# HGRN weight pairs: fourteen of sixteen row tiles through seven products, and head 0's levels ahead of the row sums

### What is the reference?

```python
def hgrn2_mix(x, S_prev, lb, w_in, norm_w, w_o):
    q, f_logit, i, z = jnp.split(x @ w_in, 4, axis=-1)
    f = lb + (1.0 - lb) * jax.nn.sigmoid(f_logit)
    k = (1.0 - lb) * jax.nn.sigmoid(-f_logit)
    q = jax.nn.silu(q.astype(f32)) * HGRN_DK ** -0.5
    ...
    def chunk_step(S, inp):
        q_c, k_c, v_c, G = inp
        ...
        A = jnp.einsum('bhtd,bhsd,bhtsd->bhts', q_c, k_c, dec)
        o = jnp.einsum('bhts,bhse->bhte', A, v_c) + jnp.einsum('bhtd,bhde->bhte', q_c * jnp.exp(G), S)
        ...
        return S, o
    ...
    o = o * lax.rsqrt(jnp.mean(o * o, axis=-1, keepdims=True) + NORM_EPS) * norm_w
    out = (o.reshape(B, T, D).astype(x.dtype) * jax.nn.silu(z)) @ w_o
    return out, S_fin
```

### What does the change do?

U becomes 7. A pair now has 7 x 7 steps in the seven products and 4 x 2 steps done directly, 57 in all. The items that are split are 896 wide, not 768, and the direct rests 256 wide, not 512. The sum S1 has no buffer of its own any more: it is written over the first half of the second raw weight tile, so S3, which reads what it overwrites, is made ahead of it, and the order is S3, S1, S2 where it was S1, S2, later S3. There are seven sets of row sums. Under head 0 the second weight split comes first, the levels stand closer together in TensorE's order, the row sums are interleaved behind them on ScalarE and VectorE and the last of them comes after all levels, and TensorE waits for all row sums ahead of product 2 of the first pair, not ahead of product 0.

```diff
-U = 6
+U = 7
...
-        S1 = sb("wS1", [P, UW])
+        S1 = raw[1][:, 0:UW]
...
                 if q == 0:
                     pe.wait_ge(s.evac, GS - 1)
-                    pe.wait_ge(s.t_lo, 2 * U)
...
                 pe.wait_ge(s.p1, q + 1)
+                if q == 0:
+                    pe.wait_ge(s.t_lo, 2 * U)
                 product(2, X, False)
...
-                at = (4, 5, 8, 11, 14) if e else (8, 10, 12, 14, 15)
-                dense(n + 2, {kt: L(m) for m, kt in enumerate(at)})
-                at = (1, 3, 6, 9, 12) if e else (2, 4, 7, 10, 13)
-                dense(n + 3, dict(zip(at, (L(5), lambda: v_by_token(e), L(6), L(7), lambda: k_by_token(e))))
-                      | {15: lambda: kv(e)})
+                tail = [L(5), lambda: v_by_token(e), L(6), L(7), lambda: k_by_token(e), lambda: kv(e)]
+                if e:
+                    dense(n + 2, dict(zip((4, 5, 8, 11, 14), map(L, range(5)))))
+                    dense(n + 3, dict(zip((1, 3, 6, 9, 12, 15), tail)))
+                else:
+                    dense(n + 2, dict(zip((8, 9, 13), map(L, range(3)))))
+                    dense(n + 3, dict(zip((0, 3, 6, 7, 9, 11, 13, 15), [L(3), L(4)] + tail)))
...
+            def weight_sum_3(q):
+                dve.wait_ge(raw_in[0], 16 * ((GS + 2 * q) // 2))
                 dve.wait_ge(raw_in[1], 16 * ((GS + 2 * q) // 2))
                 if q:
-                    dve.wait_ge(s.it_hi, ITEMS * (q - 1) + 4)
-                    dve.wait_ge(s.it_lo, ITEMS * (q - 1) + 4)
-                dve.tensor_tensor(S1[:, :], raw[1][:, 0:UW], raw[1][:, UW:2 * UW], ALU.add).then_inc(s.s1, 1)
+                    dve.wait_ge(s.it_hi, ITEMS * (q - 1) + 5)
+                    dve.wait_ge(s.it_lo, ITEMS * (q - 1) + 5)
+                else:
+                    dve.wait_ge(s.tile_ready, GS)
+                dve.tensor_tensor(S3[:, :], raw[0][:, 0:UW], S1, ALU.subtract).then_inc(s.s3, 1)
+
+            def weight_sum_1(q):
+                dve.wait_ge(s.s3, q + 1)
+                dve.tensor_tensor(S1, S1, raw[1][:, UW:2 * UW], ALU.add).then_inc(s.s1, 1)
...
             def gates_pair(e, q):
                 if q:
                     lower_first(q - 1, zs)
-                weight_sum_3(q)
                 item_lo(q, 2)
...
             def values_pair(e, q):
                 lower_first(q - 1, qr)
+                weight_sum_3(q)
+                first_q(e)
                 weight_sum_1(q)
-                first_q(e)
                 weight_sum_2(q)
                 item_lo(q, 2)
                 item_lo(q, 3)
                 take(e, 0)
                 widen(e, 0)
-                weight_sum_3(q)
                 weight_sum_4(q)
...
                 lower_second(q, zs)
                 if q < NQ - 1:
+                    weight_sum_3(q + 1)
                     weight_sum_1(q + 1)
                     weight_sum_2(q + 1)
```

ScalarE and VectorE under head 0, VectorE's part (ScalarE's follows the same order):

```diff
-                for l in range(4):
-                    take(e, l)
-                    widen(e, l)
-                    if e == 0:
-                        sums_lo(l)
-                        if l == 1:
-                            split_lo(n + 3)
+                take(e, 0)
+                widen(e, 0)
+                if e == 0:
+                    split_lo(n + 3)
+                take(e, 1)
+                widen(e, 1)
+                if e == 0:
+                    sums_lo(0)
+                take(e, 2)
+                widen(e, 2)
+                if e == 0:
+                    scaled_out(n + 2, v)
+                    sums_lo(1)
+                take(e, 3)
+                widen(e, 3)
+                if e == 0:
+                    sums_lo(2)
+                    item_lo(0, 0)
                 take(e, 4)
...
                 if e == 0:
+                    item_lo(0, 1)
+                    sums_lo(3)
+                take(e, 5)
+                widen(e, 5)
+                if e == 0:
+                    rest_lo(0, 0)
+                widen(e, 6)
+                if e < KT - 1:
                     sums_lo(4)
                     sums_lo(5)
...
-                    for j in range(U):
+                    for j in range(U - 1):
                         third_sum_lo(j)
+                    sums_lo(U - 1)
+                    third_sum_lo(U - 1)
                     chain(e)
                     scaled_out(n + 3, zs)
+                    weight_sum_3(0)
+                    weight_sum_1(0)
                     weight_sum_2(0)
```

More of the change, by code:

```diff
@@ L1403, in trunk @@
         raw, w_hi, w_lo, o = keep.raw, keep.w_hi, keep.w_lo, keep.o
-        acc, rstd, rstd2, warm = sb("acc", [P, T]), sb("rstd", [P, T]), sb("rstd2", [P, T]), sb("warm", [P, 1])
+        acc, rstd_at = sb("acc", [P, T]), nc.sbuf_base
+        rstd, rstd2, warm = sb("rstd", [P, T]), sb("rstd2", [P, T]), sb("warm", [P, 1])
         lb, oml = sb("lb", [P, KT]), sb("oml", [P, KT])
@@ L1409, in trunk @@
         vtok, ktok = sb("vtok", [P, 5, P]), sb("ktok", [P, 5, P])
+        S_at = nc.sbuf_base
         S = [sb(f"S{c}", [P, P]) for c in range(4)]
@@ L1414, in trunk @@
         W0, W1, L0, L1 = (Area(nc, f"u{n}", keep.raw_at + (2 + n) * 4 * D) for n in range(4))
-        s1_at = nc.sbuf_base
-        S1 = sb("wS1", [P, UW])
+        S1 = raw[1][:, 0:UW]
         slot = [(a.sb("it_hi", [P, UW], F32R), a.sb("it_lo", [P, UW], F32R)) for a in (W0, L0, W1)]
+        last_slot = Area(nc, "u4", L1.at)
         S2, S3 = L1.sb("wS2", [P, UW]), L1.sb("wS3", [P, UW])
-        slot.append((Area(nc, "u4", s1_at).sb("it_hi", [P, UW], F32R), Area(nc, "u5", L1.at - 4 * UW).sb("it_lo", [P, UW], F32R)))
+        slot.append((last_slot.sb("it_hi", [P, UW], F32R), last_slot.sb("it_lo", [P, UW], F32R)))
         c_hi = [a.sb("c_hi", [P, CW], F32R) for a in (W0, W1)]
@@ L1423, in trunk @@
         Tl = Area(nc, "u7", keep.lora_at).sb("Tl", [P, 2, 2, TH], F32R)
-        T42 = [Tl[:, 0:2], To[:, 0:2], To[:, 2:4], To[:, 4:6], To[:, 6:8], To[:, 9:11]]
-        T1 = [To[:, i] for i in (12, 13, 14, 15, 8, 11)]
+        Tm, Tr = sb("Tm", [P, 2, 2, TH], F32R), Area(nc, "u8", rstd_at).sb("Tr", [P, 2, TH], F32R)
+        T42 = [Tl[:, 0:2], To[:, 0:2], To[:, 2:4], To[:, 4:6], To[:, 6:8], To[:, 9:11], To[:, 12:14]]
+        T1 = [Tr, To[:, 14], To[:, 15], To[:, 8], To[:, 11], Tm[:, 0], Tm[:, 1]]
         T3_raw = [t[:, :, :].rearrange("p b v -> p (b v)")[:, TH * i:TH * i + TH] for t in (Ss, Sd) for i in range(3)]
+        T3_raw.append(Area(nc, "u9", S_at).sb("T3s", [P, TH])[:, :])
         squares = [sq, rs]
@@ L1468, in item_source @@
         def item_source(k):
-            return (raw[0][:, 0:UW], raw[0][:, UW:2 * UW], S2[:, :], S1[:, :], S3[:, :], S2[:, :], raw[1][:, UW:2 * UW])[k]
+            return (raw[0][:, 0:UW], raw[0][:, UW:2 * UW], S2[:, :], S1, S3[:, :], S2[:, :], raw[1][:, UW:2 * UW])[k]
         def weight_tile(g):
@@ L1957, in item_hi @@
                     act.wait_ge(s.tile_ready, GS - 1 if n < 2 else GS)
+                if (q, k) == (NQ - 1, ITEMS - 1):
+                    act.wait_ge(s.it_lo, n)
                 act.copy(item_slot(q, k)[0][:, :], item_source(k)).then_inc(s.it_hi, 1)
@@ L1989, in sums_hi @@
                 act.wait_ge(s.t_sum, 4 * j + 4)
+                if j in (3, 4):
+                    act.wait_ge(s.t_in, 2 * j + 4)
                 act.copy(T1[j][:, 0], even[:, half(0)]).then_inc(s.t_hi, 1)
@@ L2203, in _ @@
                     silu(qr, s.qr)
-                    for j in range(1, U):
+                    split_hi(n + 3)
+                    for j in (1, 2):
                         scaled_rows(j)
                         sums_hi(j - 1)
-                        if j == 2:
-                            split_hi(n + 3)
-                    sums_hi(U - 1)
                 if e:
@@ L2213, in _ @@
                     item_hi(0, 0)
+                    scaled_rows(3)
+                    sums_hi(2)
                     item_hi(0, 1)
+                    scaled_rows(4)
+                    sums_hi(3)
                     rest_hi(0, 0)
@@ L2217, in _ @@
                 level_out(e, 6)
+                if e == 0:
+                    scaled_rows(5)
                 if e == KT - 1:
@@ L2222, in _ @@
                 level_out(e, 7)
+                if e == 0:
+                    sums_hi(4)
+                    sums_hi(5)
+                    scaled_rows(6)
                 if e == KT - 1:
@@ L2227, in _ @@
                 if e < KT - 1:
-                    for j in range(U):
+                    for j in range(U - 1):
                         third_sum_hi(j)
+                    sums_hi(U - 1)
+                    third_sum_hi(U - 1)
                     act.wait_ge(s.evac, n + 4)
@@ L2316, in rest_lo @@
                                   ).then_inc(s.c_lo, 1)
-            def weight_sum_1(q):
+            def weight_sum_3(q):
+                dve.wait_ge(raw_in[0], 16 * ((GS + 2 * q) // 2))
                 dve.wait_ge(raw_in[1], 16 * ((GS + 2 * q) // 2))
                 if q:
```

(43 more changed lines are left out.)

### What does the profiler show before the change?

The page is one execution under the profiler, slowest core; times in us unless marked ns, Lnnn a source line. Parts: engine busy times, 40 slices in busy tenths (PEclk is TensorE's granted clock), DMA queues, the critical chain, the costliest instruction groups (busy, mean ns, idle before and its releaser), DMA issues. The chain is left out here.

```text
span 2857.4 us, 82517 instructions
## 1 busy us (share of the span) xinstructions
PE 2729.0 (96%) x36816; PEld 2567.4 (90%) x36816; DVE 1606.7 (56%) x2679; ACT 1259.3 (44%) x1869; POOL 138.4 (5%) x116
## 2 busy tenths in 40 slices
PE   6999999999999999999889988999999999999997
PEld 5899999999997888887779977999999999999997
DVE  7334313313326888887742266777677767775224
ACT  5345323324414555555432255444544445444222
POOL 0000000000001111111000002000000000000000
PEclk8999999999999999999989999999999999999998
DMA  3333333333311111112132241322233223234322
GB/s 126 108 106 113 111 110 113 112 113 136 114 66 52 54 50 54 54 54 79 35 107 89 89 154 62 103 96 95 81 113 98 93 93 111 98 120 143 136 89 102
DMA packets 86816, 273.48 MB, mean 96 GB/s; under 512 B 16448, under 2 KB 29504, under 8 KB 65984
## 3 DMA queue, kind: packets, MB, share of 16 engines
q1 hardware_dynamic: 77248, 250.37, 26.3%
q10 hardware_dynamic: 9216, 17.83, 1.7%
HBM read 221.63 MB, written 46.54 MB: 94 GB/s over the span
## 5 line engine op out<-in xcount | busy, mean ns | idle before, releaser
L136 PE MATMUL w_pair<-a_x_hi,keep_w_hi 128*128 128x272 f32 x2016 | 428.5, 294 | 19.5 <-DVE a_x_lo L1059 18.6
L136 PE MATMUL w_pair<-a_x_lo,keep_w_hi 128*128 128x272 f32 x2016 | 419.5, 289 | 0.0
L136 PE MATMUL w_pair<-a_x_hi,keep_w_lo 128*128 128x272 f32 x2016 | 417.3, 288 | 0.0
L1045 DVE TENSOR_TENSOR keep_w_lo<-keep_raw,keep_w_hi 128x2048 fp32r<-128x2048 f32 x63 | 144.4, 2292 | 469.8 <-ACT keep_w_hi L798 469.8
L136 PEld LDWEIGHTS w_pair<-a_x_hi,keep_w_hi 128*128 128x128 f32 x2016 | 320.2, 189 | 25.9 <-issue 20.9
L136 PEld LDWEIGHTS w_pair<-a_x_lo,keep_w_hi 128*128 128x128 f32 x2016 | 318.0, 189 | 0.0
L136 PEld LDWEIGHTS w_pair<-a_x_hi,keep_w_lo 128*128 128x128 f32 x2016 | 317.8, 189 | 0.0
L136 PE MATMUL t_pair<-t_x_hi,keep_w_hi 128*128 128x272 f32 x1216 | 261.6, 297 | 18.0 <-DVE t_x_lo L2412 9.1
L136 PE MATMUL t_pair<-t_x_lo,keep_w_hi 128*128 128x272 f32 x1216 | 253.1, 289 | 0.0
L136 PE MATMUL t_pair<-t_x_hi,keep_w_lo 128*128 128x272 f32 x1216 | 252.9, 289 | 0.0
L812 ACT ACTIVATE a_stage<-w_pair 128x544 f32<-128x544 f32 x64 | 40.1, 626 | 425.1 <-PE w_pair L136 425.1
(11 more groups left out here) (448 smaller groups left out, 6138.0 us busy)
## 6 DMA issues: line engine op xcount, KB each, us to landing
keep_raw<-in_w_in SPq DMA_DIRECT2D x64, 1024.0 KB, 5.0
keep_raw<-in_hgrn_in SPq DMA_DIRECT2D x64, 1024.0 KB, 5.0
keep_raw<-in_rwkv_wo SPq DMA_DIRECT2D x16, 1024.0 KB, 5.0
keep_raw<-in_hgrn_wo SPq DMA_DIRECT2D x16, 1024.0 KB, 5.0
t_Ss<-in_hgrn_s SPq DMA_DIRECT2D x16, 512.0 KB, 7.2
out_hgrn_s<-t_Sd SPq DMA_DIRECT2D x16, 512.0 KB, 8.1
scr_r<-a_stage ACTq DMA_DIRECT2D x16, 272.0 KB, 2.1
scr_k<-a_stage ACTq DMA_DIRECT2D x16, 272.0 KB, 2.1
```

The costliest lines, as they stand in the source:

```text
L136: mm = pe.matmul(out[:, a, 0:TH], w, x[:, kt, a * TH:(a + 1) * TH], start=(kt == order[0] and n == 0), stop=(kt == order[-1] and n == 2))
L1045: dve.tensor_tensor(w_lo[b][:, :], raw[n % 2][:, :], w_hi[b][:, :].bitcast(F32), ALU.subtract).then_inc(p.raw_lo, 1)
```

### How fast was the old version?

| quantity | value |
|---|---|
| median of 3 runs | 2856.55 us (2856.38 to 2859.77) |
| the profiled execution's own time | 2859.19 us |
| its span | 2857.4 us |
| TensorE matmul busy | 2729.0 us (96%) |
| VectorE busy | 1606.7 us (56%) |
| ScalarE busy | 1259.3 us (44%) |
| GpSimd busy | 138.4 us (5%) |
| first and last start of a matmul of the seven products | 1756.2 and 2570.9 us |

### What was expected?

The prediction took TensorE to bound the kernel where the change acts, busy 99.84 of 100 us. Its terms, -10 (dropped steps) - 10 (head 0) + 2 (values-pair waits), gave -18 us: 2838 us, range 2829 to 2850 us.

### What happened to the run time?

Run time went up by 1.5%.

The changed kernel takes 2900.51 us (median of 4 runs, 2897.51 to 2903.71) against 2856.47 us for the kernel before: a ratio of 1.0147, with a 95% interval of 1.0135 to 1.0160, 44 us slower. Its profiled execution has a span of 2901.8 us, 44.4 us above the one before.

What follows compares the result with a forecast made beforehand.

Steps and rivals of the forecast that it cites:

- a removed step of three matmuls: In each of 28 pairs TensorE drops three matmuls 0.12 us apart, claimed to take 10 us off the end.
- The only margin that the new sums eat: Values pairs: 2.3 us slack ahead of product 2 is eaten, some 0.15 us of waiting in each of 14, 2 us.
- 1.1 us for the third sum: Values pairs: S3 now precedes S1 and S2, and a sum 896 wide costs 1.1 us more ahead of product 2.
- six times 0.16 us: Values pairs: six other operations in the chain ahead of product 2 grow by 0.16 us each.
- 0.7 us for the two steps: Values pairs: TensorE reaches product 2 two steps, 0.7 us, earlier, which eats into the slack there.
- Head 0 gives 10 us back: Under head 0: of 14.0 us of TensorE waits and 3 us estimated clock loss, about 10 of 17 us come back.
- The first part: Under head 0: letting levels and v go first cuts TensorE's waits of 14.0 us for a level's operand and v.
- The strongest way to end slower: All 28 pairs: VectorE falls behind its in-order chain, 1.2 us each, 34 us, 2870 us; slower by over 0.2%: 0.06.

### Why was the prediction wrong?

The prediction said 2838 us (2829 to 2850), faster with a chance of 0.87; measured were 2900.5 us, 44 us slower than before. The main cause, shown by runs: each head runs in a ring in which VectorE, after a values pair, makes the weight sums of the next pair, and behind these, in the program order of ScalarE and of VectorE, stand the copy of K and the copy of the states of the last head, which TensorE needs early in the next gates pair. Before the change this ring had no margin: K's copy came 0.2 us late for TensorE's weight load, though no matmul waited. The change puts a third sum in it and makes all of its operations wider. VectorE's stretch, from the first result that it takes in a values pair to its copy of the states, grows from 32.17 to 34.93 us, and TensorE waits 2.6 us for K's copy in each of 13 heads, 33.4 us in all. With K's copy alone moved to the front of ScalarE's queue the kernel took 2900.7 us, and TensorE waited 29.2 us for the states in its place. With both copies moved to the front of their engines' queues, and all the work of the change left as it is, it took 2857.0 us beside 2854.5 us for the kernel before. Even so the change gains nothing. From level 0 of head 1 to that of head 15 this kernel takes 820.1 us where the kernel before takes 820.2, as most of what is saved goes into waits at product 2, and head 0 takes 2.9 us more.

Point by point:

- *TensorE bounds the pairs, so a removed step of three matmuls comes off the end, 28 times, 10 us.* This is the step that failed. TensorE was busy for 99.84 of 100 us, but that says only that nothing waited, not by how much nothing waited. The step is gone from TensorE's program, yet the time of a head had a second limit, VectorE's ring, that was already reached. In the kernel with both copies first a head takes 58.25 us and not 57.6: of the 0.75 us saved in two pairs, 0.6 goes to the wait at product 2 of the values pair.
- *The only margin that the new sums eat is the 2.3 us ahead of product 2 in the values pairs, 2 us in all.* The mechanism was right and the size too small: 0.6 us each and 8.3 us in 14 pairs, not 0.15 us each. The prediction's own terms, 1.1 us for the third sum, six times 0.16 us and 0.7 us for the two steps, add to 2.8 us, which is 0.5 us over the 2.3 and not 0.15. The other place where a sum was added, the end of the values pair, was priced at nothing without a look, and it held the loss. The new order alone, at the old width, cost 13.1 us. Taking the order back at the new width gave 18 us and took the waits at product 2 away (that kernel does the same work at the same sizes, on wrong values). So the width and what else the change has make the other 26 us against before.
- *Head 0 gives 10 us back.* It cost 2.9 us: from level 0 of head 0 to that of head 1 the time is 78.31 us where it was 75.41 us. The first part came out in part: TensorE's waits under head 0 fall from 14.0 us to only 11.1 us, as new ones at the product of K and v and at product 2 of the first pair are among them, and that product 2 starts 49.7 us after level 0 (1714.64 to 1764.3) and not 53.3 us (1713.44 to 1766.7), 3.6 us earlier. But the pauses of 2.7 and 2.8 us now stand just ahead of and inside the first pair, and the clock, which was at full from before product 0 on in the kernel before, falls inside the first pair, as the windows show (before, then after):

```profile
1765.00:1770.00 5.00, 5.00 (x43) 4.96 (x43) 3.18 (x5) 0.68 (x2) 0.00 (x0) 1.00 0.60 210
1770.00:1775.00 5.00, 4.86 (x29) 3.61 (x29) 2.15 (x3) 3.34 (x6) 0.00 (x0) 1.00 0.00 0
```

```profile
1760.00:1765.00 5.00, 2.17 (x14) 1.93 (x14) 3.89 (x3) 2.90 (x5) 2.96 (x2) 0.90 0.00 0
1765.00:1770.00 5.00, 5.00 (x24) 5.00 (x24) 3.05 (x5) 0.79 (x2) 0.00 (x0) 0.50 0.62 210
1770.00:1775.00 5.00, 5.00 (x19) 3.51 (x18) 0.00 (x0) 3.35 (x5) 0.00 (x0) 0.50 0.00 0
```

  TensorE is busy for nearly all of the ten microseconds from 1765 us on in both kernels, at 1.00 (2.4 GHz) before and at 0.50 (1.2 GHz) after, which by estimate is 5 us lost there, and more up to 1778 us. About as much has to be lost there: head 0 is 3.6 us ahead at product 2 and 2.9 us behind at level 0 of head 1, 6.5 us between the two. In the kernel with both copies first, whose head 0 is as long (78.32 us), the clock stands at 0.50 from 1765 to 1770 us too. That this is the clock and not another wait is read from the windows; no run took the pauses away alone.
- *The strongest way to end slower: VectorE falls behind its in-order chain and all 28 pairs wait 1.2 us, 2870 us.* This was the right kind of cause with too small a price and too small a chance (0.06): it is 2.6 us in 13 gates pairs and 0.6 us in 14 values pairs. It was also put down to how busy VectorE is, and that was not the limit: with the same work for VectorE in another order the loss was gone. In the changed kernel VectorE is idle for 6.2 us on end later in the same gates pair, waiting for TensorE.

What stays open: of the 26 us that the change costs with the sums back in the old order, 2.9 us are head 0's, and how the others divide between the wider sums and the wider splits is not known. That kernel still has waits of 1.5 us for K's copy and 0.5 us ahead of levels, which fits the width of the operations in the stretch, but the two widths were not changed one by one. The states' copy was never moved without K's.

### What carries over to other kernels?

An engine that is busy all the time is the limit only by the margin of whoever feeds it. Before work is put on a feeding engine, find each point where the bottleneck engine takes something from it, and read how long ahead of its use it was ready; idle time elsewhere on the feeder does not help, since its queue is in order. When a stall vanishes from one consumer and appears at the next, look for the common producer behind both, and move what the bottleneck needs first to the front of each queue.

### What did the runs show of the hardware?

A pause of about 2.6 us in front of TensorE did not always cost the same. Ten heads of the changed kernel took 61.1 us and three 62.5 us with the same waits. The eight matmuls of K and v behind the pause took 1.16 us in the ten, as in the kernel before, and 2.08 us in the three. So in three heads of thirteen the pause also cost a spell at the lower level of the clock, 1.4 us each. The first row is the window with the pause in a head of 61.1 us, granted 1.00; the other two are the window with the pause and the next in a head of 62.5 us, granted 0.89 and 0.94:

```profile
2000.00:2010.00 10.00, 7.43 (x61) 6.85 (x60) 9.05 (x12) 3.66 (x8) 1.22 (x1) 1.00 0.08 11
2060.00:2070.00 10.00, 7.44 (x55) 6.49 (x53) 9.12 (x13) 3.98 (x8) 1.22 (x1) 0.89 0.00 1
2070.00:2080.00 10.00, 10.00 (x78) 9.81 (x77) 3.53 (x8) 1.83 (x3) 0.00 (x0) 0.94 0.31 107
```

A shorter pause was not cheaper in this: with K's copy moved alone, TensorE paused 2.2 us in each of thirteen heads, and six of them had such a spell. With waits of 1.0 us (the new order of the sums alone, at the old width) the heads take an even 59.2 or 59.3 us. What decides which heads lose the clock stays open. The Trainium skill, "TensorE: Matmul & The Clock Gate", section "Loop structure matters more than you think", says that matmuls that follow each other closely keep the clock up, and that a long wait for a DMA ahead of each makes them run cold. The windows behind head 0 and in the three slow heads agree, with waits for other engines in the DMA's place; in the ten other heads a pause of the same length left the clock at 1.00.
